# The first feed-forward block of a three-layer kernel by one level of Strassen's scheme

### Which function is being tuned?

```python
def rms_norm(x, g):
    xf = x.astype(jnp.float32)
    y = xf * lax.rsqrt(jnp.mean(xf * xf, axis=-1, keepdims=True) + RMS_EPS)
    return (y * g.astype(jnp.float32)).astype(x.dtype)
def swiglu(x, w_in, w_out):          # w_in 1024 x 5632, w_out 2816 x 1024
    gu = x @ w_in
    gate, up = jnp.split(gu, 2, axis=-1)
    return (jax.nn.silu(gate) * up) @ w_out
...
        h = h + mix
        h = h + swiglu(rms_norm(h, norm_ffn[i]), ffn_w_in[i], ffn_w_out[i])
        ple = (p[i] @ ple_w_proj[i]) * jax.nn.sigmoid(rms_norm(h, norm_ple[i]) @ ple_w_gate[i])
        h = h + ple
```

### What was edited?

The block's input matrices are taken as 2 x 2 blocks: 256 output channels (two gate tiles and the two up tiles that belong to them), two halves of the 1024 rows, two halves of the 1024 positions. One group (`quad`) makes its four result blocks with seven products of blocks (the Winograd form) instead of eight; an inner product is 24 matmuls. DVE makes four sums of weight blocks, in place, in one raw buffer of six blocks; the seven weight operands then pass through the same rings of high and low parts. The seven operands of the activations are made once: ACT, DVE and POOL form them from H while the last strips of the mixer run. Four of the seven products of a group add into one PSUM buffer, which ACT copies out to SBUF twice on the way, into `e`; a copy of another goes into `s`.

There are 11 inner groups. Each ends with DVE forming four hidden blocks and the four sums that the outer products need; SyncE stores these seven parts to memory (`HX`), 1.75 MB a group, in the queue in which it loads weights. Six outer groups follow, two for each of three groups of hidden tiles (8, 8 and 6). Before each pair the seven operands are loaded back, each into the place of the low part of the one before, and split by ACT and POOL or DVE. The first layer's buffers are laid out by hand in one area, which the change needs for room; the order of the last eight strips of the mixer is changed (0, 4, 1, 5, ...).

```diff
+        class Fast:
...
+            SLOT = (2, 3, 0, 1, 3, 4, 5)
+            TURN = (0, 1, 2, 0, 2, 0, 0)
...
+            def quad(self, first, second, half, between=None):
+                W, q = self.W, len(self.units)
+                if q == 0:
+                    self.before = W.loads[-1]
+                came = [("q_in_0", 16 * q + 16), ("q_in_1", 16 * q + 16), ("q_sum", 4 * q + 1), ("q_sum", 4 * q + 2),
+                        ("q_sum", 4 * q + 4), ("q_sum", 4 * q + 3), ("q_in_3", 16 * q + 16)]
+                self.units.append([W.unit(self.block(k, half).rearrange("p e (k n) -> p e k n", n=P), half, c)
...
+                a, b = W.extra(), W.extra()
...
+                self.turns.append((a, b, W.extra()))
...
+            def load(self, sp, q, k):
+                if q > 0:
+                    if k == 0:
+                        sp.wait_ge(*after("q_sum", 4 * q - 1))
+                    sp.wait_ge(*after("w_lo", self.units[q - 1][(0, 4, 5, 6)[k]] + 1))
+                half = self.half_of[q]
+                src = self.source[q][k // 2][:, :, (k % 2) * half * P:(k % 2 + 1) * half * P]
+                sp.dma_start(self.block(2 + k, half), src.rearrange("m p n -> p m n")).then_inc(*tick(f"q_in_{k}", 16))
...
+            def sum1(self, dve, q):
+                x = [self.block(k, self.half_of[q]) for k in range(6)]
+                dve.wait_ge(*after("q_in_2", 16 * q + 16))
+                dve.wait_ge(*after("q_in_3", 16 * q + 16))
+                dve.wait_ge(*after("w_lo", (self.units[q - 1][2] if q > 0 else self.before) + 1))
+                dve.tensor_tensor(x[0], x[4], x[5], ALU.add).then_inc(*tick("q_sum"))
...
+            def sum2(self, dve, q):
...
+                dve.wait_ge(*after("q_sum", 4 * q + 1))
+                if q > 0:
+                    dve.wait_ge(*after("w_lo", self.units[q - 1][3] + 1))
+                dve.tensor_tensor(x[1], x[0], x[2], ALU.subtract).then_inc(*tick("q_sum"))
+                dve.tensor_tensor(x[4], x[4], x[2], ALU.subtract).then_inc(*tick("q_sum"))
...
+            def sum4(self, dve, q):
...
+                dve.wait_ge(*after("w_lo", self.units[q][1] + 1))
+                dve.tensor_tensor(x[3], x[3], x[1], ALU.subtract).then_inc(*tick("q_sum"))
...
+            def product(self, pe, q, i, ready=None):
+                W, n, half = self.W, self.units[q][i], self.half_of[q]
+                t = self.turns[q][self.TURN[i]]
+                pe.wait_ge(*after("w_lo", n + 1))
+                if i < 3:
+                    W.enter(pe, t)
+                elif i == 3:
+                    pe.wait_ge(*after("q_x", q + 1))
+                elif i == 4:
+                    pe.wait_ge(*after("q_p", q + 1))
+                elif i == 5:
+                    pe.wait_ge(*after("q_u", q + 1))
+                for p in range(2):
+                    if i == 6:
+                        pe.wait_ge(*after("q_c22", 2 * q + p + 1))
+                    for k in range(half):
+                        if p == 0 and ready is not None:
+                            pe.wait_ge(*ready(i, k))
+                        for w, x in ((whi, self.hx), (whi, self.lx), (wlo, self.hx)):
+                            mm = pe.matmul(W.half(t, p), w[n % 3][:, 4 * p + k, :], x[i][:, k, :],
+                                           start=(i < 3 and k == 0 and w is whi and x is self.hx),
+                                           stop=(k == half - 1 and w is wlo), skip_group_check=True)
+                    if i == 5 and p == 0:
+                        mm.then_inc(*tick("q_7a"))
+                mm.then_inc(*tick("w_mm"))
...
+            def copy_x(self, act, q, free):
+                act.wait_ge(*after("w_mm", self.units[q][0] + 1))
+                if free is not None:
+                    act.wait_ge(*free)
+                act.activation(self.e[:, :, :].rearrange("p e n -> p (e n)"), self.W.flat(self.turns[q][0]), ACT.Copy)\
+                   .then_inc(*tick("q_x"))
...
+        class FastOperand:
...
+            def part(self, act, i, j):
+                m, h = {0: (j, 0), 1: (j + 4, 0), 4: (j + 4, 1)}[i]
+                act.activation(self.lr[i][:, j, :], H[:, m, h * HALF:(h + 1) * HALF], ACT.Identity, scale=pcol(self.gain, m))\
+                   .then_inc(*tick("y_raw"))
...
+            def sum(self, dve, t):
...
+                    dve.tensor_tensor(self.rms, self.rms, self.sq, ALU.add).then_inc(*tick("y_sum"))
...
+            def turned(self, dve, i, j):
+                m, h, of = {2: (j, 1, 0), 3: (j + 4, 1, 2), 6: (j + 4, 0, 3), 5: (j, 1, 4)}[i]
...
+                dve.scalar_tensor_tensor(out=self.lr[i][:, j, :], in0=H[:, m, h * HALF:(h + 1) * HALF], scalar=pcol(self.gain, m),
+                                         in1=self.lr[of][:, j, :], op0=ALU.mult, op1=ALU.subtract).then_inc(*tick("y_t"))
...
+        HX = dram("ffn_x", [len(FAST_GROUPS), 7, P, 4, HALF])
+        class FastFeed:
...
+                for g, (at, half) in enumerate(FAST_GROUPS):
+                    for j in range(half):
+                        i = at + j
+                        self.place.append((g, j))
+                        fast.quad(w_in[i:i + half + 1:half, :, :], w_in[FT + i:FT + i + half + 1:half, :, :], DT // 2,
+                                  X.plan_norm if g == j == 0 else None)
+                    self.group_end.append(len(self.place))
+                self.inner = len(self.place)
+                for at, half in FAST_GROUPS:
+                    for h in range(2):
+                        cols = slice(at * P, (at + 2 * half) * P)
+                        fast.quad(w_out[4 * h:4 * h + 2, :, cols], w_out[4 * h + 2:4 * h + 4, :, cols], half)
...
+                self.lasts = [self.inner - 1] + [self.inner + 2 * g + 1 for g in range(2)]
...
+                @block.sync
+                def _(sp):
+                    def load_x(v, i):
+                        n = self.group_end[v - 1]
+                        if i == 0:
+                            sp.wait_ge(*after("hx_g", 32 * n))
+                            sp.wait_ge(*after("hx_e", 16 * n))
+                            sp.wait_ge(*after("hx_s", 16 * n))
+                        sp.wait_ge(*after("w_mm", units[self.lasts[v - 1]][i] + 1))
+                        sp.dma_start(part(lr, v, i), HX[v - 1, i, :, 0:FAST_GROUPS[v - 1][1], :]).then_inc(*tick(f"x7_in_{i}", 16))
+                    def stored(q):
+                        k, j = self.place[q]
+                        sp.wait_ge(*after("q_h", 2 * q + 2))
+                        sp.dma_start(HX[k, 0, :, j, :], g[:, 0, 0, :]).then_inc(*tick("hx_g", 16))
+                        sp.dma_start(HX[k, 1:5:3, :, j, :].rearrange("i p n -> p i n"), g[:, 1, :, :]).then_inc(*tick("hx_g", 16))
+                        sp.wait_ge(*after("q_t", 4 * q + 4))
+                        sp.dma_start(HX[k, 2:4, :, j, :].rearrange("i p n -> p i n"), e[:, :, :]).then_inc(*tick("hx_e", 16))
+                        sp.wait_ge(*after("q_t", 4 * q + 4))
+                        sp.dma_start(HX[k, 5:7, :, j, :].rearrange("i p n -> p i n"), s[:, :, :]).then_inc(*tick("hx_s", 16))
...
+                    for q in range(count):
+                        v = self.version(q)
+                        for k in range(2):
+                            if q + 1 < count:
+                                fast.load(sp, q + 1, k)
+                        if v is not None:
+                            load_x(v, 0)
+                            load_x(v, 1)
+                        if q + 1 < count:
+                            fast.load(sp, q + 1, 2)
+                        if v is not None:
+                            load_x(v, 2)
+                        if q + 1 < count:
+                            fast.load(sp, q + 1, 3)
+                        if q < inner:
+                            stored(q)
+                        if v is not None:
+                            for i in range(3, 7):
+                                load_x(v, i)
+                    W.load(sp, at_gate[1])
...
+                    for q in range(count):
+                        v, old = self.version(q), self.version(q - 1)
+                        fast.copy_x(act, q, e_free(q))
+                        W.hi(act, units[q][3])
+                        if q == 0:
+                            X.high_whole(act, 6)
+                            X.high_whole(act, 5)
+                            X.scalar_norm(act)
+                        if old is not None:
+                            high(old, 5)
+                        W.hi(act, units[q][4])
+                        if old is not None:
+                            high(old, 6)
+                        fast.copy_p(act, q, s_free(q))
+                        W.hi(act, units[q][5])
+                        if q < inner:
+                            silu(q, 0)
+                        if v is not None:
+                            high(v, 0)
```

(163 more changed lines are left out.)

391 lines of the change are left out of this document (331 added, 60 removed).

### What did one profiled run look like?

One profiled execution on the slowest core, in us unless ns is written; L12 is line 12 of the kernel. 1 busy time (PEld: TensorE's weight loads), 2 busy tenths in 40 slices (PEclk: granted clock), 3 DMA queues, 4 the chain that ended last, 5 costly groups with the idle time before them and its releaser, 6 DMA issues. The chain is left out here.

```text
span 4182.2 us, 67248 instructions
## 1 busy us (share of the span) xinstructions
PE 3838.4 (92%) x30356; PEld 3131.4 (75%) x30356; DVE 1947.8 (47%) x1960; ACT 1256.0 (30%) x1342; POOL 916.3 (22%) x488
## 2 busy tenths in 40 slices
PE   8999999999989998577777999999998999998897
PEld 6778888888767776476674888888876888875675
DVE  5554212222445128544445445444356888837432
ACT  5552211111334348322225321111133222112412
POOL 1132423233221121223321223222322000000211
PEclk9999999999999999799998999999999999998898
DMA  2111111111111336511103111211211322223332
GB/s 91 46 48 46 57 60 46 40 51 53 36 48 49 112 109 189 159 63 61 48 31 116 51 46 52 66 57 54 67 55 50 111 80 74 79 76 95 133 104 96
DMA packets 145021, 303.62 MB, mean 73 GB/s; under 512 B 14097, under 2 KB 77585, under 8 KB 142417
## 3 DMA queue, kind: packets, MB, share of 16 engines
q1 hardware_dynamic: 127648, 263.15, 19.7%
q10 hardware_dynamic: 17088, 36.18, 2.2%
HBM read 233.75 MB, written 65.54 MB: 72 GB/s over the span
## 5 line engine op out<-in xcount | busy, mean ns | idle before, releaser
L2559 DVE SCALAR_TENSOR_TENSOR H<-hy_cu,par,H 128x1024 f32<-128x1024 f32 x120 | 153.5, 1279 | 0.0
L2559 DVE SCALAR_TENSOR_TENSOR hy_odd<-hy_cu,par,hy_odd 128x1024 f32<-128x1024 f32 x112 | 143.3, 1279 | 0.0
L219 POOL TENSOR_TENSOR wlo0A<-wraw0A,whi0A 128x1024 fp32r<-128x1024 f32 (+3 forms) x30 | 66.0, 2198 | 290.7 <-ACT whi0A L210 290.6
L479 POOL TENSOR_TENSOR flow_hl<-flow_up,flow_hh 128x1024 fp32r<-128x1024 f32 x44 | 106.5, 2419 | 94.4 <-ACT flow_hh L447 94.4
L2963 POOL MEMSET ssm_toep<- 128x4096 f32 x1 | 3.5, 3512 | 544.9 <-POOLq L2663 544.9
L1828 POOL TENSOR_TENSOR sc_NT<-sc_Gx,sc_level 128x512 f32<-128x512 f32 x80 | 100.3, 1271 | 94.1 <-PE psA L1606 74.0
L939 DVE SCALAR_TENSOR_TENSOR tm_t<-tm_xn,par,tm_t 128x1024 f32<-128x1024 f32 x24 | 35.4, 1484 | 174.5 <-ACT tm_t L799 174.5
L219 POOL TENSOR_TENSOR wlo0B<-wraw0A,whi0B 128x1024 fp32r<-128x1024 f32 (+2 forms) x29 | 60.6, 2088 | 251.0 <-ACT whi0B L210 250.9
L502 DVE TENSOR_TENSOR flow_up<-flow_up,flow_gate 128x1024 f32<-128x1024 f32 x44 | 111.3, 2528 | 6.7 <-ACT flow_gate L439 1.9
L219 POOL TENSOR_TENSOR wlo0C<-wraw0A,whi0C 128x1024 fp32r<-128x1024 f32 (+3 forms) x29 | 62.7, 2162 | 183.2 <-ACT whi0C L210 183.2
L219 POOL TENSOR_TENSOR wlo0A<-wraw0B,whi0A 128x1024 fp32r<-128x1024 f32 (+3 forms) x29 | 53.7, 1851 | 218.0 <-ACT whi0A L210 218.0
(11 more groups left out here) (1288 smaller groups left out, 11500.9 us busy)
## 6 DMA issues: line engine op xcount, KB each, us to landing
sc_ops<-rw_arbkv SPq DMA_DIRECT2D x16, 1280.0 KB, 6.0
wraw1A<-hybrid_in_dram SPq DMA_DIRECT2D x24, 512.0 KB, 3.5
wraw1B<-hybrid_in_dram SPq DMA_DIRECT2D x24, 512.0 KB, 3.5
wraw0A<-ffn_in_dram SPq DMA_DIRECT2D x22, 512.0 KB, 3.3
wraw0B<-ffn_in_dram SPq DMA_DIRECT2D x22, 512.0 KB, 3.3
wraw1A<-ffn_in_dram SPq DMA_DIRECT2D x22, 512.0 KB, 3.3
wraw1B<-ffn_in_dram SPq DMA_DIRECT2D x22, 512.0 KB, 3.3
wraw0A<-rkv_dram SPq DMA_DIRECT2D x16, 512.0 KB, 3.7
```

What stands on the lines that cost most here:

```text
L219: pl.tensor_tensor(wlo[n % 3][:, 0:kt, :], wraw[n % 2][:, 0:kt * P].rearrange("p (k n) -> p k n", n=P), whi[n % 3][:, 0:kt, :].bitcast(fp3 ...
L479: pl.tensor_tensor(hl[:, i, :], up, hh[:, i, :].bitcast(fp32), ALU.subtract)\
L2559: op = dve.scalar_tensor_tensor(out=acc, in0=c[:, j:j + T], scalar=w, in1=acc, op0=ALU.mult, op1=ALU.add)
```

### How long did it take before?

| | before |
|---|---|
| time, median of 3 runs (lowest to highest) | 4178.8 us (4171.17 to 4187.15) |
| span of the profiled execution | 4182.2 us |
| PE busy, of the span | 3838.4 us (92%), 30356 instructions |
| DVE busy | 1947.8 us (47%) |
| ACT busy | 1256.0 us (30%) |
| POOL busy | 916.3 us (22%) |
| HBM read, written | 233.75 MB, 65.54 MB |

### What was expected?

The prediction took TensorE to bound the block and summed 89 - 16 - 20 - 10 - 8 = 35 us gained, near 4140 us. Its range was 4098 to 4190 us with 8 chances in 10.

### Did it help?

The edit hardly moved the run time (-0.27%).

| | before | changed |
|---|---|---|
| time, median of 15 runs (lowest to highest) | 4178.13 us (4169.02 to 4187.8) | 4167.11 us (4155.11 to 4180.93) |
| ratio, 95% interval | | 0.9973 (0.9963 to 0.9984) |
| span of the profiled execution | 4182.2 us | 4166.1 us |
| PE busy | 3838.4 us | 3751.9 us |
| DVE, ACT, POOL busy | 1947.8, 1256.0, 916.3 us | 2240.2, 1371.2, 1117.4 us |

What follows compares the result with a forecast made beforehand.

Steps and rivals of the forecast that it cites:

- The saving: In the whole block, 396 of 3168 matmuls go, at about 0.225 us each: 89 us, all on the path.
- The tail of an inner group: From an inner group's seventh product to the next group's fourth: 1.5 us lost on each of 11 groups, 16 in the sum.
- The rival forecast: The tail and the shared PSUM bank stall TensorE some 7 us in each of 17 groups, giving 4209 us; slower 0.16.
- The start and the end of the block: At the block's start and end together, another 10 us lost.
- The handovers: At three places operands return from memory and POOL's order makes a weight wait: 12 us first, 4 at each other.
- The clock: After gaps in TensorE's work, a lower clock (0.83 where PE was 69% busy) costs some 8 us.

### Why was the prediction wrong?

It said 4140 us, a gain of 35 us by its sum; the change brought 11 (4167.1 us after 4178.1, 0.27%). The start, the end and the three handovers, where the seven operands come back from memory, cost 53 us more than it put, 8 of which it had set aside for the clock; 21 us came the other way, from a larger saving and a smaller tail, and that was luck.

**The saving: right, a little small.** 396 matmuls fewer were put at 89 us. The products without a pause give 98.6 us: 2772 matmuls at 0.227 us are 628.3 us, and the block before took 726.9. Most of the difference is that before, the 1056 matmuls on the output matrix came every 0.233 us, against 0.227 for those on the input matrices, 7 us in all.

**The tail of an inner group: too large.** 16 us were to be lost, 1.5 in each of 11 groups, on the way from the seventh product over DVE, the stores and the copy to the next group's fourth product. The nine groups after the first lost 4.4 us together, 2.0 of it behind the slow first group; PE was busy for 346.8 of 347 us there. The rival forecast, a stall of 7 us in each of the 17 groups, did not come either. Stores in the weights' queue cost next to nothing in the run of the inner groups.

**The start and the end of the block: the step that failed, 10 us put where 44.6 were lost.** The first group of seven products took 63.7 us against 38.1 without a pause, and the end, the last group with the way to the next stage, lost 19.0; 33.0 of the 44.6 us are plain waits of TensorE. The prediction gave POOL 17 us of work for a group's weights and gave its 10 us no working. It left out what the first group adds: four of the seven operands were not ready when the block began, and their low parts, 20.4 us on POOL, ran from 13 to 40 us after its first matmul, among the weights' low parts, with DVE forming the operands at the same time. With these four low parts left out the first group took 49.2 us and the kernel 4149.8. Put in a better order among the weights' low parts, they let the first group take 59.3 us: it is the work more than its place. The end was not taken apart by an experiment. The trace shows TensorE waiting 7.5 us for DVE to free the last group's shared PSUM buffer, while DVE is making the operand of the next stage, and then 8.4 us for that stage's second weight, whose high part ACT makes only after 8.7 us of waiting for DVE in the same work. With DVE's additions put first the former wait vanished and the latter became 15.4.

**The handovers: half of the mechanism right, 20 us put where 38.6 were lost.** A weight's low part does wait on POOL behind an operand, as forecast: 12.8 us at the first handover, though only 1.7 at the other two together, where 4 had been put on each. At the first, POOL was not full: it sat idle for 18.2 us before that operand, because SyncE had begun its load only behind the last inner group's stores. What was missed is 13.4 us of waits for DVE's additions that free the shared PSUM buffer (6.0, 5.2 and 2.2), which stand in DVE's list behind an operand's low part. The operands' low parts take POOL and DVE at once, and these two do not work side by side. A low part of 128x2048 on DVE took 2.28 us where POOL was idle; where POOL had begun one 1 us earlier it took 6.64, and ended 2.1 us after POOL's. The Trainium skill, on the page "SBUF — State Buffer", in "Who interferes with whom", says that a DVE instruction with two inputs in SBUF contends with a GpSimd instruction that reads SBUF, as its second input comes through a read interface that the two share. The same section of the Trainium skill says that the order of issue decides which of the two engines blocks. The trace agrees, with the numbers just given. So the two engines' lists become one queue, and an order that helps one product hurts the next: with the additions that free the PSUM buffer put ahead of DVE's low parts, the waits they had caused fell to at most 1 us, but the groups behind lost more than these gained, the block took 3.8 us longer, and the kernel 4174.3 us. With the loads of the operands put ahead of the last stores, 31.7 of the 38.6 us remained and the kernel took 4163.8; with the operands' low parts left out as well, 3.3 remained and it took 4132.0.

**The clock: too small, 8 us put where some 16 were lost.** The pauses do bring the clock down: in the 10 us behind a stretch in which PE was busy for 6 of 10, the granted clock is 0.66 on average, between full (2.4 GHz) and half (1.2 GHz). By the timeline of TensorE, 77 matmuls behind pauses came every 0.43 us or so in place of 0.227, an estimate of 16 us from their distances. These are in the numbers above, which count a group's whole loss.

**The main cause, outright:** of 98.6 us that the seven products save, 87.6 go back where TensorE waits for operands to be made, 62.5 of them as plain waits and some 16 in slower matmuls behind these: 25.6 at the block's start, 38.6 around the three handovers, 19.0 at its end, 4.4 elsewhere. At the start and the handovers most of it is the making of the operands' low parts on POOL and DVE: leaving it out gave 14.5 us back in the first group, and at the handovers 28.4 beyond the 6.9 that came from beginning the operands' loads ahead of the stores. The loads back, the high parts and the stores are small beside that: with all of them left in and the loads first, 3.3 us remained at the handovers.

What stays open: how the 19.0 us at the end divide between DVE's list and ACT's, as no run changed ACT's; how much of the handovers' loss is the low parts' own time and how much the blocking of DVE and POOL by each other, as no run set them apart; and the 11.1 us that the first group loses without its four low parts (2.8 of them a wait for the operand's first low parts, 2.1 one for DVE before the next group, 1.9 one for a weight's low part, 1.3 the norm's matmuls).

### What carries over to other kernels?

A scheme that saves multiplications pays where its extra sums and splits are spread evenly, as in the inner groups here; where a whole set of operands is made at once, count the elementwise work of that stretch against the TensorE time that covers it, not the average of the stage, and see what stands ahead of its loads in their queue. Count work on DVE and POOL with both inputs in SBUF as one engine's where it falls together, as the traces here show it. And when a small edit takes a wait away, look one product further: where the engines are full, the wait only moves.

### What did the runs show that was not expected?

An elementwise product of 128x1024 took 1.23 us on DVE where it began no later than POOL's instruction, and 3.3 us on average where it began behind one, within the same groups; each of the eighteen of the latter kind ended 1.08 or 1.09 us after POOL's instruction. Matmuls of one form had two rates in the kernel before, 0.227 us from one to the next in the products with the input matrices and 0.233 in those with the output matrix, which read another operand buffer; in the changed kernel both ran at 0.227, and why is open. And behind pauses of 5.2 (in the first group), 6.0 and 12.8 us the next product took 3.1, 1.5 and 1.4 us longer than without.
